# Small TensorE products on alternating quadrants and column tiles in a gated-delta decoder layer

## What was changed

Eight edits, in four kinds:

1. `join1` and `join2` take the matrices in the outer loop and the places in the inner one, so that products one after the other lie in different quadrants. The third product of `join2` goes to column 32 for even matrices and 96 for odd ones.
2. `join3` and `join4` give places: matrix q goes to column 0 (even) or 64 (odd) in `join3`, and to the diagonal place (0,0) or (64,64) in `join4`. The results lie on 128 partitions x 256 columns where they lay on 64 x 512; `t64` and `xs2` take that shape, and half their space.
3. The copies follow: ACT copies the two diagonal blocks of `t64` in four pieces (two before), the block of `join2` in two (one before), `xs2` in one of 128 x 256 (64 x 512 before); DVE copies `U` after `join4` in two (one before).
4. `key_sums`, `turn_ab` and `gate_sums` split each product into four of 32 weight columns, in the four column tiles.

```diff
-            t64, xs2 = (sb(n, [P // 2, Q, P // 2], stack=delta) for n in ("t64", "xs2"))
+            t64, xs2 = (sb(n, [P, Q // 2, P // 2], stack=delta) for n in ("t64", "xs2"))
...
                     # ACT, join1
-                        act.activation(t64[0:NB, :, 0:NB], t32[g % 2][0:NB, :, :], ACT.Copy)
-                        act.activation(t64[NB:2 * NB, :, NB:2 * NB], t32[g % 2][NB:2 * NB, :, :], ACT.Copy).then_inc(sem("t64_diag"), 1)
+                        for odd in range(2):
+                            for r in range(2):
+                                at = slice(odd * P // 2 + r * NB, odd * P // 2 + (r + 1) * NB)
+                                ins = act.activation(t64[at, :, r * NB:(r + 1) * NB], t32[g % 2][r * NB:(r + 1) * NB, odd::2, :], ACT.Copy)
+                        ins.then_inc(sem("t64_diag"), 1)
                     # ACT, join2
-                        act.activation(t64[NB:2 * NB, :, 0:NB], by(b_join[NB:2 * NB, 0:Q * NB], Q), ACT.Copy).then_inc(sem("t64_made"), 1)
+                        for at in (NB, 3 * NB):
+                            ins = act.activation(t64[at:at + NB, :, 0:NB], by(b_join[at:at + NB, 0:Q // 2 * NB], Q // 2), ACT.Copy)
+                        ins.then_inc(sem("t64_made"), 1)
                     # ACT, join3
-                        act.activation(xs2[:], by(b_join[0:P // 2, :], Q), ACT.Copy).then_inc(sem("xs2_made"), 1)
+                        act.activation(xs2[:], by(b_join[:, 0:Q // 2 * (P // 2)], Q // 2), ACT.Copy).then_inc(sem("xs2_made"), 1)
                     # DVE, join4
-                        dve.tensor_copy(U[g % 2][0:P // 2, :, P // 2:P], by(b_join[0:P // 2, :], Q)).then_inc(sem("u_made"), 1)
+                        for odd in range(2):
+                            made = by(b_join[odd * P // 2:(odd + 1) * P // 2, Q // 2 * (P // 2):], Q // 2)
+                            ins = dve.tensor_copy(U[g % 2][0:P // 2, odd::2, P // 2:P], made)
+                        ins.then_inc(sem("u_made"), 1)
                     # PE, turn_ab
-                            last = pe.matmul(b_misc[:, i * 2 * H:(i + 1) * 2 * H], lhsT, both[:], start=True, stop=True)
+                            for c in range(0, P, 32):
+                                last = pe.matmul(b_misc[c:c + 32, i * 2 * H:(i + 1) * 2 * H], lhsT[:, c:c + 32], both[:], start=True, stop=True,
+                                                 tile_position=(0, c))
                     # PE, gate_sums
-                        pe.matmul(b_misc[:, SUMS:SUMS + Q], upto[:], flat, start=True, stop=True)
-                        pe.matmul(b_misc[:, SUMS + Q:SUMS + 2 * Q], ones[:], flat, start=True, stop=True).then_inc(sem("g_summed"), 1)
+                        for at, table in ((SUMS, upto), (SUMS + Q, ones)):
+                            for c in range(0, P, 32):
+                                last = pe.matmul(b_misc[c:c + 32, at:at + Q], table[:, c:c + 32], flat, start=True, stop=True, tile_position=(0, c))
+                        last.then_inc(sem("g_summed"), 1)
                     # PE, key_sums
-                            last = pe.matmul(by(b_even[:, 0:2 * Q], Q)[:, q, :], squared_keys(g)[:, q % H, cols_m(q // H)], ones[:, 0:2],
-                                             start=True, stop=True)
+                            for c in range(0, P, 32):
+                                t0 = q // H * P + c
+                                last = pe.matmul(by(b_even[c:c + 32, 0:2 * Q], Q)[:, q, :], squared_keys(g)[:, q % H, t0:t0 + 32], ones[:, 0:2],
+                                                 start=True, stop=True, tile_position=(0, c))
                     # PE, join1
-                        for lo in (0, 2 * NB):
-                            hi = slice(lo + NB, lo + 2 * NB)
-                            for q in range(Q):
+                        for q in range(Q):
+                            for lo in (0, 2 * NB):
+                                hi = slice(lo + NB, lo + 2 * NB)
                                 last = pe.matmul(b_join[lo:lo + NB, ...], n_[hi, q, lo:lo + NB], u[hi, q, hi], ..., tile_position=(lo + NB, lo))
                     # PE, join2
-                        for lo in (0, 2 * NB):
-                            at = slice(lo, lo + NB)
-                            for q in range(Q):
+                        for q in range(Q):
+                            for lo in (2 * NB, 0):
+                                at = slice(lo, lo + NB)
                                 pe.matmul(b_join[at, ...], t32[g % 2][at, q, :], xs1[at, q, :], ..., tile_position=(lo, lo))
-                        for q in range(Q):
-                            last = pe.matmul(b_join[NB:2 * NB, q * NB:(q + 1) * NB], xs1[0:NB, q, :], t32[g % 2][0:NB, q, :], ..., tile_position=(0, NB))
+                            to = NB + q % 2 * 2 * NB
+                            last = pe.matmul(b_join[to:to + NB, q // 2 * NB:(q // 2 + 1) * NB], xs1[0:NB, q, :], t32[g % 2][0:NB, q, :], ..., tile_position=(0, to))
                     # PE, join3
-                            last = pe.matmul(b_join[0:half, q * half:(q + 1) * half], n_[half:P, q, 0:half], u[half:P, q, half:P], ...)
+                            to = slice(q % 2 * half, (q % 2 + 1) * half)
+                            last = pe.matmul(b_join[to, q // 2 * half:(q // 2 + 1) * half], n_[half:P, q, 0:half], u[half:P, q, half:P],
+                                             ..., tile_position=(half, to.start))
                     # PE, join4
-                            last = pe.matmul(b_join[0:half, q * half:(q + 1) * half], t64[:, q, :], xs2[:, q, :], ...)
+                            at = slice(q % 2 * half, (q % 2 + 1) * half)
+                            last = pe.matmul(b_join[at, (Q + q) // 2 * half:((Q + q) // 2 + 1) * half], t64[at, q // 2, :], xs2[at, q // 2, :],
+                                             ..., tile_position=(at.start, at.start))
```

More of the change, by code:

```diff
@@ L135 @@
         "squares": (138.01, 138.01, 138.01, 138.01, 138.01, 138.01, 138.01, 138.01),
-        "load": (173.01, 176.01, 177.01, 197.02, 182.01, 197.04, 197.03, 205.02, 213.01, 202.01, 205.01, 214.01, 216.01, 217.01,
[5 rows of a table removed]
+        "load": (173.01, 176.01, 177.01, 197.02, 182.01, 197.04, 197.03, 205.02, 213.01, 202.01, 205.01, 214.01, 216.01, 217.01, 219.01, 229.02, 229.03, 235.03, 229.01, 235.02, 235.01, 242.01, 244.01, 248.01, 249.01, 254.01, 256.01, 260.02, 260.01, 266.01, 269.02, 269.01, 275.01, 277.01, 281.01, 282.01, 289.01, 288.01, 291.01, 296.01, 301.01, 300.01, 303.01, 310.01, 309.01, 313.01, 316.01, 322.01, 321.01, 328.01, 327.01, 331.01, 335.01, 336.01, 339.01, 346.02, 346.01, 348.01, 353.01, 358.01, 357.01, 362.01, 364.01, 369.01, 368.01, 371.01, 381.01, 381.02, 380.01, 386.01, 388.01, 391.01, 396.01, 395.01, 398.01, 401.01, 404.01, 414.01, 410.01, 413.01, 422.01, 421.01, 426.01, 425.01, 430.01, 434.01, 438.01, 437.01),
         "own_consts": (211.01,),
@@ L278 @@
         "pairs": (33.02, 45.01, 72.01, 91.03, 119.03, 137.04, 166.05, 185.04),
-        "turn_v": (48.02, 78.01, 99.01, 114.01, 119.04, 132.03, 143.04, 166.02, 177.04, 184.01, 192.01, 205.01, 207.01, 215.01, 221.01,
-            229.04),
-        "turn_k": (69.01, 95.02, 112.01, 119.01, 125.02, 143.02, 148.02, 167.01, 179.01, 185.06, 201.01, 205.02, 212.01, 215.05,
-            226.04, 233.01),
-        "read_state": (70.01, 91.04, 116.01, 122.01, 132.01, 138.01, 148.01, 169.01, 183.01, 187.01, 197.01, 205.03, 214.04, 215.06,
[1 row of a table removed]
+        "turn_v": (48.02, 78.01, 99.01, 114.01, 119.04, 132.03, 143.04, 166.02, 177.04, 184.01, 192.01, 205.01, 207.01, 215.01, 221.01, 229.04),
+        "turn_k": (69.01, 95.02, 112.01, 119.01, 125.02, 143.02, 148.02, 167.01, 179.01, 185.06, 201.01, 205.02, 212.01, 215.05, 226.04, 233.01),
+        "read_state": (70.01, 91.04, 116.01, 122.01, 132.01, 138.01, 148.01, 169.01, 183.01, 187.01, 197.01, 205.03, 214.04, 215.06, 226.08, 232.01),
         "join1": (86.01, 91.05, 128.01, 143.06, 175.01, 180.01, 197.02, 219.02),
@@ L288 @@
         "join4": (88.01, 104.02, 133.02, 161.01, 177.03, 187.03, 214.01, 226.05),
[L289 to L292 removed]
+        "solve": (90.02, 101.01, 117.02, 124.01, 137.01, 143.03, 166.01, 175.02, 185.02, 187.04, 197.03, 208.01, 215.02, 219.01, 229.01, 233.02),
+        "update_state": (91.02, 108.01, 119.02, 125.03, 137.03, 143.05, 166.04, 175.03, 185.03, 189.01, 204.01, 208.02, 215.03, 226.03, 229.02, 235.01),
         "turn_q": (214.02, 215.04),
@@ L1418, in _ @@
                         pe.wait_ge(sem("xs1_made"), g + 1)
-                        for lo in (0, 2 * NB):
-                            at = slice(lo, lo + NB)
-                            for q in range(Q):
+                        for q in range(Q):
+                            for lo in (2 * NB, 0):
+                                at = slice(lo, lo + NB)
```

(12 more changed lines are left out.)

54 lines of the change are left out of this document (17 added, 37 removed), and 25 rows, old and new, of the table ORDER.

## What the kernel has to compute

```python
gc = jnp.cumsum(gdec, axis=...)                      # gate sums
k  = l2norm(k)                                       # needs the sum of squares of each key
kk = einsum('bnihd,bnjhd->bnhij', k_beta, k) * decay
A  = eye + where(strict, kk, 0)
T  = triangular_solve(A, eye)                        # inverse of a unit lower triangular matrix
u  = T @ v_beta ;  w = T @ (k_beta * exp(gc))
# scan over chunks: v_new = u - w S ; S = S * exp(g_last) + k_dec^T v_new
```

## The kernel as it stood

| | us |
|---|---|
| median of 3 runs | 686.53 (686.08 to 688.4) |
| the profiled execution's own time | 686.9 |
| its span, core 7 | 684.8 |
| spans of the 8 cores | 674.3 to 684.8 |
| PE busy | 625.2 |
| DVE busy | 512.6 |
| ACT busy | 414.3 |

### Profiler output for the unedited kernel

The page is one execution under the profiler, slowest core; times in us unless marked ns, Lnnn a source line. Parts: engine busy times, 40 slices in busy tenths (PEclk is TensorE's granted clock), DMA queues, the critical chain, the costliest instruction groups (busy, mean ns, idle before and its releaser), DMA issues.

```text
span 684.8 us, 15039 instructions; the slowest of 8 cores (674.3 to 684.8 us)
## 1 busy us (share of the span) xinstructions
PE 625.2 (91%) x5688; PEld 606.2 (89%) x5688; DVE 512.6 (75%) x1265; ACT 414.3 (60%) x1053; POOL 94.2 (14%) x295
## 2 busy tenths in 40 slices
PE   1999998999999999999988599979999999999990
PEld 0989998989999998989978599969999999999990
DVE  4777699888988889988989888765766666454434
ACT  3899977688678867747656463545555555343320
POOL 0236406231031510401100300000000000000000
PEclk9999999999999999999999899989999999999995
DMA  8824613423012430231233730429445455563514
GB/s 237 266 90 120 170 48 108 85 90 93 1 22 74 110 111 1 62 82 32 55 111 116 191 101 1 168 80 207 165 181 189 182 179 169 182 212 125 187 60 62
DMA packets 49252, 80.90 MB, mean 118 GB/s; under 512 B 22998, under 2 KB 32278, under 8 KB 49052
## 3 DMA queue, kind: packets, MB, share of 16 engines
q1 hardware_dynamic: 49180, 79.94, 39.1%
HBM read 76.18 MB, written 3.75 MB: 117 GB/s over the span
## 4 chain that ended last, share of the span: by engine, by line
PE 72%; DVE 12%; ACT 5%; POOL 3%; DMA 3%; issue 3%; SPq 0%; DVEq 0%; POOLq 0%; ACTq 0%
PE bank L1298 19%; PE bank L1299 18%; PE bank L1300 18%; PE bank L1307 7%; PE bank L1395 2%; DVE part L1055 2%; DVE blk L1056 2%; PE bank L1312 2%; DVE xraw L988 1%; DMA gb<-g_dram 1%; DVE y L949 1%; PE bank L1585 1%; PE bank L1414 1%; DMA blk<-n_dram 1%; PE bank L1442 1%
## 5 line engine op out<-in xcount | busy, mean ns | idle before, releaser
L1298 PE MATMUL bank<-xc,w_kv 128*128 128x256 f32 (+1 forms) x512 | 153.6, 300 | 0.9 <-ACT line L776 0.5
L1299 PE MATMUL bank<-xc,w_kv 128*128 128x256 f32 (+1 forms) x512 | 146.5, 286 | 0.0
L1300 PE MATMUL bank<-xc,w_kv 128*128 128x256 f32 (+1 forms) x512 | 146.4, 286 | 0.0
L938 DVE TENSOR_TENSOR w_cut<-w_raw,w_cut 128x1024 fp32r<-128x1024 f32 x88 | 106.2, 1220 | 41.3 <-ACT w_cut L683 41.0
L683 ACT ACTIVATE w_cut<-w_raw 128x1024 fp32r<-128x1024 f32 x88 | 92.6, 1060 | 73.1 <-PE bank L1300 52.1
L1298 PEld LDWEIGHTS bank<-xc,w_kv 128*128 128x128 f32 x512 | 99.5, 194 | 4.8 <-issue 2.3
L1299 PEld LDWEIGHTS bank<-xc,w_kv 128*128 128x128 f32 x512 | 99.5, 194 | 0.0
L1300 PEld LDWEIGHTS bank<-xc,w_kv 128*128 128x128 f32 x512 | 99.2, 194 | 0.0
L949 DVE SCALAR_TENSOR_TENSOR y<-line,taps,y 128x256 f32<-128x256 f32 x192 | 79.3, 481 | 4.2 <-ACT line L776 3.8
L1298 PE MATMUL bank<-z,w_cut 128*128 128x258 f32 x256 | 73.0, 285 | 0.0
L1298 PE MATMUL bank<-h,w_cut 128*128 128x258 f32 x256 | 72.9, 285 | 0.0
(11 more groups left out here) (294 smaller groups left out, 1421.3 us busy)
## 6 DMA issues: line engine op xcount, KB each, us to landing
w_raw<-in_w_up SPq DMA_DIRECT2D x32, 512.0 KB, 4.6
w_raw<-in_w_down SPq DMA_DIRECT2D x32, 512.0 KB, 4.7
xtok<-in_xt SPq DMA_DIRECT2D x16, 512.0 KB, 7.0
w_raw<-in_w_own SPq DMA_DIRECT2D x16, 512.0 KB, 6.2
xraw<-in_xg SPq DMA_DIRECT2D x7, 1024.0 KB, 8.8
gb<-g_dram SPq DMA_DIRECT2D x9, 512.0 KB, 5.4
y<-in_w_kv SPq DMA_DIRECT2D x8, 512.0 KB, 10.1
w_raw<-in_w_o SPq DMA_DIRECT2D x8, 512.0 KB, 5.0
```

Source lines behind the costliest of these rows:

```text
L938: return dve.tensor_tensor(to, src, hi.bitcast(F32), ALU.subtract)
L1298: pe.matmul(out, wt[:, 1, k, :], xt(0, k), start=k == 0 and n == 0, stop=False, skip_group_check=True)
L1299: pe.matmul(out, wt[:, 0, k, :], xt(1, k), start=False, stop=False, skip_group_check=True)
L1300: last = pe.matmul(out, wt[:, 0, k, :], xt(0, k), start=False, stop=k == KT - 1, skip_group_check=True)
```

## Measured

Change in run time: -1.1%.

The changed kernel takes 678.76 us (median of 4; 677.83 for the fastest) where the kernel before takes 687.46 (median of 4) in the same session. The ratio of the two is 0.989, 95% interval 0.9866 to 0.9915, so about 7.6 us less. Now and then an execution of either kernel runs with one die at a lower clock; each of the two medians above has one such execution in it, every ratio here leaves them out. The profiled execution took 679.2 us, its span is 677.5 us and its slowest core is core 4. PE's busy time fell from 625.2 to 605.7 us.

A forecast was written before the change was run, and what follows sets the result against it. PE was taken as the bound from 120 to 242 and 395 to 425 us, DVE from 242 to 395. Stage terms -1.3, -7.1, -0.4, -1.6 gave -10.4 us from 686.9: 676.5, forecast 676 us; range 670 to 685.

The forecast's parts named there:

- The price of the bursts: PE's bursts of small products, key sums and four joins: 2.8 us shorter per group, 22.4 us in 8 groups.
- The entry to a tiled burst: Start of each burst split into places on PE: entering it costs 0.1 us.
- A floor on starts: Rival for PE's bursts: passes never start less than some 25 ns apart; 684 us, chance 0.08.
- Row tiles that exclude each other on a bank: Rival for the joins: join1 and join4 gain nothing, join2 about 0.25 us; 681 us, chance 0.06.
- To 120 us: Stage to 120 us: three key sums save 2.55 us, half counted as ACT is nearly full, -1.3 us.
- The copies: ACT's and DVE's copies around the joins: ACT +0.25 us a group, in its free time from 120 us; DVE +0.15.
- From 120 to 242 us: Stage where PE leads: three key sums and three groups' joins save 8.4 us, 85% counted, -7.1 us.
- Waits of more than 3 us for DVE or ACT: Sign of being wrong: PE waiting for DVE or ACT more than 3 us between 120 and 242 us.
- From 242 to 395 us: Stage where DVE leads: -1.0 us of waits for PE, +0.6 for longer copies, -0.4 us; earlier gain kept.
- From 395 to 425 us: Last group's joins on PE: -1.95 us, +0.35 for the copies between, -1.6 us.
- DVE takes over earlier: Rival for 120 to 242 us: DVE's order binds, a third of the -7.1 us is left; 681.5 us, chance 0.18.

The follow-up runs named there:

- e6: The kernel before with only the change's extra ACT and DVE copies, products as before: ratio 1.0038 to the kernel before, 2.6 us slower.
- e3: Changed kernel with products nobody reads put ahead of three of PE's waits: ratio 0.9888 to the kernel before.
- e4: Changed kernel with one SiLU on ACT, one gate sum and one gate turn on PE moved to later slots: ratio 0.9891 to the kernel before.
- e9: Changed kernel with the last group's elimination moved from VectorE to GpSimd: ratio 0.9957 to the kernel before, 4 to 5 us slower than the changed kernel.

## Review

### Why the prediction came out as it did

The time, 678.8 us, lies in the range and 2.8 us above the forecast. Part of the agreement is luck: the stage that was to bring most brought 5.0 us less than its term, and 1.7 of the 7.6 us lie where the change touches nothing. Step by step:

- **The price of the bursts: right in kind, a little too small.** 2.8 us a group was predicted, 3.1 measured; key sums -0.96 for -0.85, join2 -0.81 for -0.65, the others as said. The entry to a tiled burst was put at 0.1 us and is that. The run with the loops exchanged shows the reason for the key sums: the overlap comes from the alternating places.
- **A floor on starts: refuted.** Steps of 8.6 ns over 64 passes leave no room for it. The Trainium skill (TensorE: Matmul & The Clock Gate, "Wait — 56ns, not 53.3ns?") has a floor of about 25 ns between starts; the measurement decides against it for these products.
- **Row tiles that exclude each other on a bank: refuted.** Join1 and join4, whose two places lie in different row groups and write other partitions of one bank, took half their time. The Trainium skill's rule (TensorEngine Tiling (Array Packing), Gotcha 1: PSUM Pressure) would have kept their length; this trace disagrees.
- **To 120 us**: -1.3 predicted, -1.8 measured from the first tile to join1 of group 0.
- **The copies.** ACT's groups after (line, form, count, busy us, mean ns), to be read against the earlier trace rows:

```profile
L764 ACT ACTIVATE t<-t 32x128 f32<-32x128 f32 x32 | 9.9, 308 | 0.5
L770 ACT ACTIVATE t<-bank 32x128 f32<-32x128 f32 x16 | 4.3, 270 | 6.6 <-DVE U L1035 6.4
```

  Ahead of join3 ACT has 4 x 0.31 for 2 x 0.42 us of before and 2 x 0.27 for 0.38: 0.57 us more, where 0.46 was predicted; ahead of join4 it has 0.40 for 0.60, 0.20 less and about as predicted. That ACT's free time hides them was wrong at join3, as the run with the copies alone shows.
- **From 120 to 242 us: the step that failed.** "I count 85%, -7.1": measured is -2.1. PE led there because the others were just in time. The prediction weighed DVE's free 20 us as a sum and named ACT and POOL only in passing, and ended in 85%; but PE waits for single results (`t`, `kd`, `gt_all`), each of them late by a few tenths to 2 us as soon as PE is early, 4.5 us more than before in all. Waits of more than 3 us for DVE or ACT in this stretch were named in the prediction as a sign of being wrong, and the sign came. The rest is the clock, which the prediction thought of from 300 us on and not here: 3.8 us more at 1.2 GHz, which at the price of e6 is 1.7 us. From 300 us on the clock is a little lower too, 4.3 us more at 1.2 GHz from join1 of group 5 to that of group 7.
- **From 242 to 395 us**: -0.4 predicted, -0.2 measured. The number came out, and "DVE leads" is half of its reason: VectorE relieved alone brings 1.2 us there, TensorE relieved alone 0.2, both 8.8. So VectorE does swallow the change's gain, but in the kernel before it was not the only bound: from 242 to 300 us PE had 56.8 of 58 us beside it. Behind 305 us, where PE had idle time, VectorE's relief alone brought 0.8 us, so "that stretch is DVE's" is not borne out, and what sets the pace of the kernel before there stays open. That what was gained before 242 us "is kept, as DVE gets its inputs earlier by as much" is wrong: e3 and e4 came some 2 us early by group 5 and lost half or more of it by group 7. DVE at 95% has no room to start earlier, and near 375 us the own tokens' decays wait for a transfer.
- **From 395 to 425 us**: -1.6 predicted, -1.7 measured.
- **The rival "DVE takes over earlier"** had the right size for the stage from 120 to 242 us (a third left, -2.4; its terms add up to 681 rather than 681.5) and mostly the wrong owner: with VectorE relieved, the change is worth -3.0 in this piece instead of -2.1. Of PE's 7.1 us of waits on core 4, 5.2 are for ScalarE and GpSimd and 1.9 for VectorE; with VectorE relieved no wait for it is left there, and ScalarE's and GpSimd's remain.

What stays open: how much of the idle time from 120 to 242 us is ScalarE's order and how much its sum. Of the three waits that e3 and e4 filled or moved one lies in that piece, ahead of join3. The piece went from 107.1 us to 106.4 and 106.5, though 4.2 and 2.5 us less of it ran at half clock: most of that came back as other waits.

### What to carry to other kernels

A burst of small products is as long as the reuse of one place in the array: go from place to place with each product, and 64 narrow passes take the time of 5 wide ones at one place. Before TensorE time is counted as gain, look in the stage for single results that arrive just in time, not only for engines with free time; every one of them can become a wait, and a wait can halve TensorE's clock for longer than it lasted. Where two engines are nearly full, relieve both in the same step: from 242 to 395 us either alone brought next to nothing here.

### What the runs showed of the hardware

Passes with 32 weight columns that go from place to place in the array start 8.6 ns apart over 64 passes, and such passes at one place 27 to 29 ns apart.

VectorE steps with both inputs in SBUF stood still beside GpSimd's work on large operands. In the changed kernel, core 2, GpSimd's timeline:

```profile
379.85 1.90 POOL L610 TENSOR_TENSOR qkm<-gb,g_sum 128x1024 f32<-128x1024 f32 x1 [5.99 <-DMA gb<-g_dram]
381.89 1.09 POOL L611 TENSOR_SCALAR_AFFINE_SELECT qkm<-qkm 128x1024 f32<-128x1024 f32 x1
```

and VectorE's:

```profile
379.56 0.34 DVE L1016 TENSOR_TENSOR part<-blk 32x184 f32<-32x184 f32 x1
379.94 2.00 DVE L1017 TENSOR_TENSOR blk<-blk,part 32x184 f32<-32x184 f32 x1
381.98 1.18 DVE L1016 TENSOR_TENSOR part<-blk 32x168 f32<-32x168 f32 x1
```

Two steps of some 0.34 us take 2.00 and 1.18 us, each until 0.2 us behind the end of a GpSimd instruction; in e9, beside 60 small GpSimd instructions, VectorE's convolution went from 477 to 762 ns. The Trainium skill (SBUF — State Buffer, "SBUF: two separate sides") says that the two engines share a pair of ports, held for a whole instruction by the one that comes first, and that a VectorE operation with two inputs in SBUF is among those held up. The trace agrees: R and the state updates, with one input in PSUM, kept their 0.34 us in e9 (346 and 344 ns).
